# A hybrid decoder step: rotation per projection chunk, head transposes and prompt attention between the rows of other projection chunks, and 14 cache copies issued at the dense stage

## The chip, the cores and the metric

The kernel runs on one core of a Trainium2 chip. The metric is device microseconds of one execution of the whole program; less is better. All work is one launch: the engines (TensorE = PE, VectorE = DVE, ScalarE = ACT, GpSimd = POOL, SyncE = SP) each have an instruction list of their own, executed in order, and wait for one another on semaphores that the program names.

## What is computed

One layer for 256 prompt tokens and 8 decode sequences of 8 tokens each, d = 2048, all in float32:

```
q, k, v, z, gb = split_projection(h, w_in)          # 2048 -> 6144, 12 chunks of 512 columns
q, k = rope(q, pos), rope(k, pos)
att  = combine_branches([dilated_branch(q, k, v, w // d, d) for w, d in ((128,1),(512,4),(2048,16))])
conv = gb * short_conv(z_ext, w_conv)                # z = gc * u
h = layer_norm(ALPHA * h + concat(att, conv) @ w_out)
h = layer_norm(ALPHA * h + peer_ffn(h, ...))         # top-16 product keys, expert rows gathered
h + sigmoid(h @ ple_gate) * (p @ ple_proj)
```

The decode sequences attend over a cache of 2048 positions (keys and values, 64 MiB each over the 8 sequences), and the caches are written out again, moved on by 8 positions. That copy is DRAM to DRAM, 128 pieces of 1020 KB.

## The kernel before

**Weights.** A weight matrix comes in pieces of 1 MiB (512 rows by 512 columns; four pieces are one chunk of 512 output columns). SP loads piece p into one of two raw slots (`load_piece`, L391; it waits until piece p-2 has been split). ACT makes its rounded high part (`hi`, L603; it waits for the load and until PE has used piece p-2), POOL subtracts to get the low part (`low`, L543), and PE multiplies high and low parts with the activations (`split_mm`, L1502). Pieces 0 to 23 are q, k and v (`token_piece`), 24 to 47 the convolution's six chunks (`feature_piece`, 48 matmuls each), 48 to 63 are w_out, 64 to 79 the PEER queries.

**Order.** PE does the 24 pieces of q, k, v; DVE copies each chunk out (`token_copies`) and, after chunk 3, rotates q and k of whole token tiles (`rope(t)`). When DVE sets `rope_ok`, PE transposes the 16 heads of q and k (L1570 to L1579), then does the prompt attention of 8 heads (L1580 to L1609): scores, DVE's maximum, ACT's exponential, DVE's normalisation, PE's transposes, ACT's copy, PE's product with v, DVE's copy.

**Decode stage.** The 24 pieces of the convolution are spread over the 8 batches (decode sequences). Pieces 24 and 25 come first; batch b is then on PE: `batch_scores(b)` over five key parts, two pieces, `prob_transposes(b)`, `batch_outputs(b)` over five value parts. GAP[b] = 1 gives the batch a third piece, before `out_transposes(b)`; where GAP[b] = 0, `out_transposes(b)` stands behind `batch_scores(b+1)` and ahead of that batch's pieces. Cache parts (1 MiB each, ten for a batch) go through seven slots: part n is loaded once `kv_used` says that PE is done with part n-7.

The three lists that this stage depends on, as they stand before:

```
SP   (L440..L473)  w 26, 27 loaded early; next_piece() = w 28; then for each b:
                   5 parts, next_piece(), next_piece(), 5 parts, [GAP: next_piece()], 1 copy
ACT  (L680..L692)  hi 26, hi 27; then for each b:
                   exps(b), next_hi(), prob_copies(b), next_hi(), out_copies(b), [GAP: next_hi()]
PE   (L1679..L1703) pieces 24, 25; then for each b as described above
```

`out_copies(b)` (L668) brings batch b's output from PSUM, and `out_transposes(b)` (L1670) waits for it. At the end of the stage SP waits for the attention's low parts (`att_lo`, L479), reloads the tokens (L480, L481) and goes on with what is left of w_out.

**Dense stage.** After the expert rows of the prompt have been gathered and dotted (L1311, L577), one-hot matmuls build a gate matrix, and then 256 half blocks of rows of peer_v (`v_raw`, L517) are multiplied with it.

Of the kernel before, what the change touches and what calls it, by code (L numbers as in the profile page):

```python
# [8 lines left out]
DC = D - DA  # L9
# [24 lines left out]
GAP = (1, 0, 1, 1, 0, 1, 1, 1)  # L34
# [18 lines left out]
T_MID = [(t, g, g + (4 if t else 0)) for t in range(3) for g in range(4)]  # L53
OUT_BANKS = ((0, 1, 4, 5), (2, 3, 6, 7))
# [7 lines left out]
def decoder_step(nc, x_p, x_s, st_k, st_v, k_parts, v_parts, st_c, p_p, p_s, w_in, w_conv, w_out, ln1_g, ln1_b,  # L62
# [49 lines left out]
    crow = at("conv_state_rows", [2 * NB, DC], f32, 72 * KB)  # L112
# [32 lines left out]
    ptc = at("probs_T_new", [TS, 64], f32, 143 * KB + 256)  # L145
    dec = at("decode_T", [128, KT, 2 * TS], f32r, 108 * KB)
# [100 lines left out]
    subn = at("subkeys_rows", [128, 2, 128], f32, 76 * KB + 512)  # L247

    ctx = ExitStack()
    with ctx:  # L250
# [61 lines left out]
        def T_part(use, t, g, low):  # L312
            k4, (c0, r) = slice(4 * g, 4 * g + 4), TILES[t]
            if t == 0 and use != 1:
                return (dec2 if use == 2 else dec)[:, k4, TS * low:TS * (low + 1)]
# [60 lines left out]
        def _(sp):  # L376
# [58 lines left out]
            sp.dma_start(okp, qkv_p[:, :, DA:2 * DA]).then_inc(out_s, 16)  # L435
            sp.dma_start(ovp, qkv_p[:, :, 2 * DA:3 * DA]).then_inc(out_s, 16)
            for b in range(NB):
                sp.dma_start(oks[b, PAST - NS:PAST, :], qkv_s[b * NS:(b + 1) * NS, DA:2 * DA]).then_inc(out_s, 16)
# [14 lines left out]
            part, piece = [KVS], [28]  # L453
# [12 lines left out]
            for b in range(NB):  # L466
# [6 lines left out]
                copies(1)  # L473
# [126 lines left out]
        def _(act):  # L600
# [34 lines left out]
            A(thi[:, :, 0:TS], dec[:, :, 0:TS].bitcast(f32), ACT.Copy)  # L635
            A(tlo[:, :, 0:TS], dec[:, :, TS:2 * TS].bitcast(f32), ACT.Copy).then_inc(dec_T, 1)
            his(2, 24)

            for j in range(16):
                act.wait_ge(qk_T, j + 1)  # L640
                A((qs, ks)[j % 2][:, j // 2, :], PS[:, 2 + j % 6, 0:TS], ACT.Copy)
                A((qp, kp)[j % 2][:, j // 2, :], PS[:, 2 + j % 6, TS:N], ACT.Copy).then_inc(qk_ok, 1)
# [8 lines left out]
            for h in range(HEADS):  # L651
# [4 lines left out]
                A(ppt[:, e, :, :].rearrange("p a c -> p (a c)"), PS[:, 2 + e, 0:384], ACT.Copy).then_inc(s_pok, 1)  # L656

# [16 lines left out]
            nxt = [26]  # L674
# [229 lines left out]
        def _(dve):  # L904
# [18 lines left out]
            def prompt_out(h):  # L923

                dve.wait_ge(s_pv, h + 1)
                V.tensor_scalar(att[:, h, TS:N], PS[:, 4 + h % 2, 0:TP], 1.0, None, ALU.mult).then_inc(s_po, 1)
# [13 lines left out]
            def rope(t):  # L940
                r = TILES[t][1]
                hd = 2 * HEADS
                src = (qkv_s[:, 0:2 * DA] if t == 0 else qkv_p[:, t - 1, 0:2 * DA]).rearrange("p (h d) -> p h d", h=hd)
                x1, x2 = src[:, :, 0:DH // 2], src[:, :, DH // 2:DH]
                cb = cosb[0:r, t, :].unsqueeze(1).broadcast_to([r, hd, DH // 2])
                sb_ = sinb[0:r, t, :].unsqueeze(1).broadcast_to([r, hd, DH // 2])
                tm = [rtmp[0:r, j, :].rearrange("p (h d) -> p h d", h=hd) for j in range(4)]
                for j, (a, b) in enumerate(((x1, cb), (x2, sb_), (x2, cb), (x1, sb_))):
                    m = V.tensor_tensor(tm[j], a, b, ALU.mult)
                link(m)  # L950
                V.tensor_tensor(x1, tm[0], tm[1], ALU.subtract)
                link(V.tensor_tensor(x2, tm[2], tm[3], ALU.add))
# [3 lines left out]
            dve.wait_ge(acc_free, 4)  # L956
            dve.wait_ge(c2_in, 160)
# [5 lines left out]
            dve.wait_ge(acc_free, 6)  # L963
            V.memset(nmx[:, :, :], 0.0).then_inc(rope_ok, 1)
# [58 lines left out]
            for h in range(HEADS):  # L1023
# [16 lines left out]
                if h > 0:  # L1040
                    prompt_out(h - 1)
            prompt_out(HEADS - 1)
# [52 lines left out]
            u_copies(6)  # L1095
            decode_out(0)
            masked_max(1)
# [3 lines left out]
            u_copies(7)  # L1101
            normalise(2)
            decode_out(2)
            masked_max(3)
            normalise(3)
            conv_inputs(8)
            decode_out(3)
            masked_max(4)
            normalise(4)
            masked_max(5)  # L1110
            decode_out(4)
            conv_inputs(9)
            normalise(5)
            convolution()
            decode_out(5)
            masked_max(6)
# [369 lines left out]
        def _(pe):  # L1486
# [23 lines left out]
            def token_piece(pc, k, bank, bufs=W_MAIN, tiles=(0, 1, 2)):  # L1510
# [4 lines left out]
                d, th, tl, base = (dec2, thi2, tlo2, TS) if bufs is W_GATE else (dec, thi, tlo, 0)  # L1515
# [10 lines left out]
                if 2 in tiles:  # L1526
                    m.then_inc(w_used, 1)

            def feature_piece(pc, k, bank):

                pe.wait_ge(w_lo_ready, pc + 1)
                s = k % 2
                for kk in range(KP):
                    q = k * KP + kk
                    for j in range(4):
                        cc = slice(j * 128, (j + 1) * 128)
                        m = split_mm(PS[:, bank + j, 0:N], (whi[:, s, kk, cc], wlo[:, s, kk, cc]),
                                     (thi[:, q, :], tlo[:, q, :]), q == 0, q == KT - 1)
                m.then_inc(w_used, 1)
# [25 lines left out]
            for h in range(2):  # L1565
                for k in range(PPC):
                    token_piece(h * 4 + k, k, 4 * h)
            chunks(token_piece, 2, 2, True)

            pe.wait_ge(rope_ok, 1)  # L1570
            for j in range(16):
                if j >= 6:
                    pe.wait_ge(qk_ok, j - 5)
                col = (j % 2) * DA + (j // 2) * DH
                for t in range(3):
                    c0, r = TILES[t]
                    src = qkv_s[:, col:col + DH] if t == 0 else qkv_p[:, t - 1, col:col + DH]
                    m = TR(PS[:, 2 + j % 6, c0:c0 + r], src, ident[0:r, 0:r])
                m.then_inc(qk_T, 1)  # L1579
            pe.wait_ge(qk_ok, 16)  # L1580
# [8 lines left out]

            prompt_scores(0)  # L1590
            prompt_scores(1)
            pe.wait_ge(s_neg, 1)
            prompt_scores(2)
            for h in range(HEADS):
# [4 lines left out]
                pe.wait_ge(s_prob, h + 1)  # L1599
                for a in range(3):  # L1600
# [3 lines left out]
                if h >= 2:  # L1604
                    pe.wait_ge(s_po, h - 1)
                vals = lambda t: qkv_p[:, t, 2 * DA + h * DH:2 * DA + (h + 1) * DH]
                MM(PS[:, 4 + e, 0:128], vals(0), ppt[:, e, 0, :], start=True, stop=True)
                MM(PS[:, 4 + e, 128:256], vals(0), ppt[:, e, 1, :], start=True, stop=False)
# [391 lines left out]
```

## Time and profile before

| | |
|---|---|
| timed runs | 2490.1, 2494.15 and 2497.6 us; median 2494.15 |
| profiled execution | span 2482.5 us from the first to the last instruction; 11.65 us less than the median, which lies around the span |
| busy share of the span | PE 76%, DVE 69%, POOL 45%, ACT 37% |
| mean granted TensorE clock | 0.866 |
| DMA | 882.00 MB, mean 355 GB/s |

The stages in us from the span's start: q, k, v projection to 208.5; head transposes to 226.9; prompt attention to 260.5; decode stage with the convolution to 571.3; w_out to about 680; PEER queries and selection to 850; gathered prompt rows to 1530; gate matrix to 1582; peer_v with the decode rows to 2330; gate at the end. The profile's clock column gives TensorE's granted clock as a share of 2.4 GHz, so 0.50 is 1.2 GHz. A window row gives, for one stretch, the busy time of each engine with its number of instructions, the clock, the share of DMA engines that were busy, and the rate moved.

### The profile page before, as it was taken

What the parts mean: (1) busy time and instruction counts of PE and PEld (TensorE: products, weight loads), DVE (VectorE), ACT (ScalarE), POOL (GpSimd) and SP (SyncE); (2) the same over time, 40 slices, a digit from 0 to 9 for tenths busy, and PEclk for the clock granted to TensorE, in tenths of its full rate; (3) what the DMA queues carried; (4) which work ended last, traced back from release to release, by engine and by line L of the source; (5) the groups of instructions that cost most, each with busy time, mean ns of one, the idle gap of its engine ahead of it and who ended that gap; (6) DMA issues with size and microseconds to landing.
All of it is one profiled execution on the core that took longest, in us unless ns stands there. A gap on an engine that the chain in (4) does not pass through costs nothing.

```text
span 2482.5 us, 27095 instructions
## 1 busy us (share of the span) xinstructions
PE 1882.2 (76%) x10342; PEld 1559.1 (63%) x10342; DVE 1716.9 (69%) x2410; ACT 926.8 (37%) x1461; POOL 1114.4 (45%) x484
## 2 busy tenths in 40 slices
PE   6998899899959945444230323899999999999798
PEld 5885778787859734434120223777777777787676
DVE  1066232422146998987999999899898998897723
ACT  3223122223223311111470894644445444444332
POOL 3663233335626446887767884122222222220154
PEclk9998899999989977676555556999999999999899
DMA  9997999997999889999999997499999999998547
GB/s 346 390 387 271 370 414 415 384 382 268 372 345 358 319 329 373 407 421 422 421 391 393 422 421 296 183 396 382 375 389 361 357 373 372 361 383 301 211 186 262
DMA packets 131568, 882.00 MB, mean 355 GB/s; under 512 B 18962, under 2 KB 20562, under 8 KB 55540
## 3 DMA queue, kind: packets, MB, share of 16 engines
q1 hardware_dynamic: 76148, 477.65, 50.4%
q0 software_dynamic: 55296, 402.68, 40.2%
q8 instruction: 80, 1.31, 0.2%
q14 instruction: 44, 0.36, 0.0%
HBM read 871.28 MB, written 141.63 MB: 408 GB/s over the span
## 4 chain that ended last, share of the span: by engine, by line
issue 29%; PE 23%; DVE 21%; POOL 14%; DMA 11%; ACT 2%; POOLq 0%; SPq 0%; ACTq 0%; DVEq 0%
DVE expert_rows L1311 7%; PE psum L1506 7%; PE psum L1508 7%; DMA v_raw<-in_peer_v 7%; PE psum L1507 7%; POOL expert_rows L577 6%; POOL w_lo L547 6%; DMA expert_rows<-in_peer_u,experts 4%; DVE v_lo L1448 2%; DVE x_tokens L1392 2%; DVE expert_rows L1383 2%; ACT v_hi L876 1%; PE psum L1785 1%; DVE chunk_one_hot L1252 1%; DVE chunk_one_hot L1254 1%
## 5 line engine op out<-in xcount | busy, mean ns | idle before, releaser
L547 POOL TENSOR_TENSOR w_lo<-w_raw,w_hi 128x2048 fp32r<-128x2048 f32 x80 | 372.8, 4660 | 463.4 <-ACT w_hi L608 463.4
L1311 DVE SCALAR_TENSOR_TENSOR expert_rows<-expert_rows,x_tokens 128x2048 f32<-128x2048 f32 x238 | 538.5, 2289 | 49.3 <-DMA expert_rows<-in_peer_u,experts 48.3
L577 POOL DMA_INDIRECT expert_rows<-in_peer_u,experts x238 | 462.1, 1942 | 173.0 <-DVE expert_rows L1311 103.6
L1506 PE MATMUL psum<-v_hi,gate_matrix_hi 128*128 128x512 f32 x1024 | 406.5, 397 | 29.6 <-DVE v_lo L1448 29.0
L876 ACT ACTIVATE v_hi<-v_raw 128x1024 fp32r<-128x1024 f32 x256 | 271.5, 1061 | 396.9 <-DMA v_raw<-in_peer_v 314.3
L1507 PE MATMUL psum<-v_lo,gate_matrix_hi 128*128 128x512 f32 x1024 | 400.2, 391 | 0.0
L1508 PE MATMUL psum<-v_hi,gate_matrix_lo 128*128 128x512 f32 x1024 | 400.1, 391 | 0.0
L1448 DVE TENSOR_TENSOR v_lo<-v_raw,v_hi 128x1024 fp32r<-128x1024 f32 x256 | 309.7, 1219 | 74.4 <-ACT v_hi L876 73.9
L608 ACT ACTIVATE w_hi<-w_raw 128x2048 fp32r<-128x2048 f32 x80 | 153.2, 1915 | 375.0 <-PE psum L1508 278.2
L1506 PEld LDWEIGHTS psum<-v_hi,gate_matrix_hi 128*128 128x128 f32 x1024 | 192.8, 188 | 94.2 <-issue 32.7
L1785 PE MATMUL psum<-one_hot_first_gated,one_hot_second 128*128 128x128 f32 x320 | 74.7, 409 | 214.4 <-ACT one_hot_first_gated L791 210.3
L1508 PEld LDWEIGHTS psum<-v_hi,gate_matrix_lo 128*128 128x128 f32 x1024 | 193.0, 188 | 41.1
L1507 PEld LDWEIGHTS psum<-v_lo,gate_matrix_hi 128*128 128x128 f32 x1024 | 193.2, 189 | 38.0
L585 POOL DMA_INDIRECT expert_rows<-in_peer_u,experts_decode x64 | 85.6, 1337 | 287.5 <-DVE expert_rows L1383 279.5
L585 POOL DMA_INDIRECT expert_rows<-in_peer_v,experts_decode x64 | 91.8, 1435 | 270.5 <-DVE x_tokens L1392 256.1
L1506 PE MATMUL psum<-act_T_hi,w_hi 128*128 128x320 f32 x640 | 203.5, 318 | 5.8 <-DVE conv_z L981 2.0
L1785 PEld LDWEIGHTS psum<-one_hot_first_gated,one_hot_second 128*128 128x128 f32 x320 | 64.6, 301 | 224.7 <-ACT one_hot_first_gated L791 219.2
L1507 PE MATMUL psum<-act_T_lo,w_hi 128*128 128x320 f32 x640 | 200.9, 314 | 0.0
L1508 PE MATMUL psum<-act_T_hi,w_lo 128*128 128x320 f32 x640 | 200.9, 314 | 0.0
L1799 PE MATMUL psum<-identity,ansposed_expert_rows 128*128 128x128 f32 x288 | 58.6, 356 | 131.9 <-DMA ansposed_expert_rows<-in_peer_u,experts 131.2
L1392 DVE SCALAR_TENSOR_TENSOR x_tokens<-expert_rows,dots,x_tokens 128x2048 f32<-128x2048 f32 x64 | 150.1, 2345 | 0.0
L1383 DVE SCALAR_TENSOR_TENSOR expert_rows<-expert_rows,x_tokens 128x2048 f32<-128x2048 f32 x64 | 146.1, 2283 | 0.0
(329 smaller groups left out, 3372.5 us busy)
## 6 DMA issues: line engine op xcount, KB each, us to landing
v_raw<-in_peer_v SPq DMA_DIRECT2D x256, 512.0 KB, 7.1
out<-in_state_attn_k SPq DMA_DIRECT2D x64, 1020.0 KB, 10.7
out<-in_state_attn_v SPq DMA_DIRECT2D x64, 1020.0 KB, 10.9
w_raw<-in_w_in SPq DMA_DIRECT2D x48, 1024.0 KB, 8.1
cache_part<-in_k_parts SPq DMA_DIRECT2D x40, 1024.0 KB, 10.9
cache_part<-in_v_parts SPq DMA_DIRECT2D x40, 1024.0 KB, 12.5
w_raw<-in_w_out SPq DMA_DIRECT2D x16, 1024.0 KB, 7.0
w_raw<-in_peer_wq SPq DMA_DIRECT2D x16, 1024.0 KB, 7.5
```

Source lines behind the costliest of these rows:

```text
L547: nc.gpsimd.tensor_tensor(l_, r_, h_.bitcast(f32), ALU.subtract).then_inc(w_lo_ready, 1)
L577: pool.indirect_dma_start(ring[slot_of(n)][:, :], None, u_tab, bass.IndirectOffsetOnAxis(idx_p[:, t - 1, j:j + 1], 0)).then_inc(u_in[slot_ ...
L585: pool.indirect_dma_start(ring[i % DSLOT][:, :], None, u_tab if i < 64 else v_tab, bass.IndirectOffsetOnAxis(idx_d[:, i % 64:i % 64 + 1], ...
L876: A(vhi[m % HS][:, :], vrl[m % RL][:, :], ACT.Copy).then_inc(vh_ok, 1)
L1311: V.scalar_tensor_tensor(out=g, in0=g, scalar=1.0, in1=xt[:, t, :], op0=ALU.mult, op1=ALU.mult, accum_out=hdot[:, t, j:j + 1]).then_inc(u_ ...
L1383: V.scalar_tensor_tensor(out=g, in0=g, scalar=1.0, in1=ydec, op0=ALU.mult, op1=ALU.mult, accum_out=hdot[:, 0, i:i + 1]).then_inc(d_free, 1)
L1392: V.scalar_tensor_tensor(out=ydec, in0=g, scalar=hdot[:, 0, i - 64:i - 63], in1=ydec, op0=ALU.mult, op1=ALU.add).then_inc(d_free, 1)
L1448: V.tensor_tensor(vlo[m % RL][:, :], vrl[m % RL][:, :], vhi[m % HS][:, :].bitcast(f32), ALU.subtract).then_inc(vl_d, 1)
L1506: MM(out, lh, rh, start=start, stop=False)
L1507: MM(out, lh, rl, start=False, stop=False)
L1508: return MM(out, ll, rh, start=False, stop=stop)
L1785: m = MM(PS[:, build_bank(g), j * NK:(j + 1) * NK], seconds(g)[:, j, :], firsts(g)[:, j, :], start=True, stop=True)
```

## The change

It does the following:

- `rope` takes a chunk (512 columns, all three token tiles) and runs after each of the chunks 0 to 3 is copied out; `rope_ok` is set after chunk 3.
- The transposes of head j stand behind row j of the 16 rows of projection chunk 5 (`head_transposes`, two PSUM banks in turn), and ACT's copies of them between its `hi` of pieces 22 to 25.
- Pieces 24 to 27 are cut into 16 rows (`feature_rows`), and these stand between the steps of the prompt attention on PE (`next_rows`); ACT's `hi` of 26 to 29 stand behind every second head.
- The decode stage then starts with pieces 28 and 29; GAP becomes (0,0,0,0,0,0,1,1).
- Of the 22 copies that SP issued around prompt attention and in the batches, 8 stay (6 and 2) and 14 go behind the gathered prompt rows at the dense stage.
- Memory: the decode activations for the input projection, two small inputs and the value outputs' PSUM banks are placed elsewhere; DVE's order around `u_copies`, `conv_inputs` and `decode_out` is changed to suit.

The core of the diff:

```diff
-GAP = (1, 0, 1, 1, 0, 1, 1, 1)
+GAP = (0, 0, 0, 0, 0, 0, 1, 1)
@@ SP
             sp.wait_ge(rope_ok, 1)
             sp.dma_start(okp, qkv_p[:, :, DA:2 * DA]).then_inc(out_s, 16)
+            for b in range(NB):
+                sp.dma_start(oks[b, PAST - NS:PAST, :], ...)
+            copies(6)
+            sp.wait_ge(out_s, 16 * (1 + NB))
+            sp.wait_ge(qk_T, 16)
+            load_part(0)
+            load_w(26)
+            sp.wait_ge(acc_free, 6)
             sp.dma_start(ovp, qkv_p[:, :, 2 * DA:3 * DA]).then_inc(out_s, 16)
             for b in range(NB):
-                sp.dma_start(oks[b, PAST - NS:PAST, :], ...)
                 sp.dma_start(ovs[b, PAST - NS:PAST, :], ...)
-            load_w(26)
             load_w(27)
-            copies(14)
-            sp.wait_ge(out_s, 16 * (2 + 2 * NB))
-            sp.wait_ge(qk_T, 16)
-            load_part(0)
+            copies(2)
             sp.wait_ge(s_score, HEADS)
             load_part(1)
             load_part(2)
+            load_w(28)
+            load_w(29)
+            sp.wait_ge(out_s, 16 * (2 + 2 * NB))
             sp.wait_ge(s_po, HEADS)
             for n in range(3, KVS):
                 load_part(n)
-            part, piece = [KVS], [28]
+            part, piece = [KVS], [30]
...
                 if GAP[b]:
                     next_piece()
-                copies(1)
...
                 if m == 2:
+                    sp.wait_ge(u_free, len(VEC_ROWS) - 3)
+                    copies(8)
                     sp.wait_ge(x_acc, 2)
                 if m == 3:
+                    copies(6)
                     sp.wait_ge(ab_mm, GROUPS)
@@ ACT
-            his(2, 24)
-            for j in range(16): ...
+            his(2, 20)
+            for k in range(PPC):
+                for j in range(4 * k, 4 * k + 4):
+                    head_copies(j)
+                hi(22 + k, k % 2)
...
                 A(ppt[:, e, :, :]..., PS[:, 2 + e, 0:384], ACT.Copy).then_inc(s_pok, 1)
+                if e == 1:
+                    hi(26 + h // 2, (h // 2) % 2)
...
-            nxt = [26]
+            nxt = [30]
@@ DVE
             for c in range(4):
                 token_copies(c)
-            rope(1)
-            rope(2)
+                rope(c)
+            V.memset(nmx[:, :, :], 0.0).then_inc(rope_ok, 1)
             token_copies(4)
-            rope(0)
             token_copies(5)
@@ PE
+            for k in range(PPC):
+                in_piece(20 + k, k, 4, head_transposes)
             pe.wait_ge(qk_ok, 16)
...
+            def next_rows(count):
+                for _ in range(count):
+                    k, kk = divmod(rows[0], KP)
+                    feature_rows(24 + k, k, 4, kk)
+                    rows[0] += 1
             prompt_scores(0)
             prompt_scores(1)
+            next_rows(1)
             prompt_scores(2)
+            next_rows(1)
             for h in range(HEADS):
...
                 m.then_inc(s_pT, 1)
+                if h + 1 < HEADS:
+                    next_rows(1)
                 pe.wait_ge(s_pok, h + 1)
...
+                if h + 1 < HEADS:
+                    next_rows(1)
-            pe.wait_ge(s_po, HEADS)
-            pe.wait_ge(dec_T, 1)
-            done = [24]
+            done = [28]
             next_feature()
             next_feature()
+            pe.wait_ge(s_po, HEADS)
             for b in range(NB):
```

## Rows read from the trace of the kernel before

**Rows 1.** Window of decode stage: us, busy (count) per engine, clock, DMA share, GB/s
```profile
260.00:575.00 315.00, 288.77 (x2841) 244.47 (x2842) 92.38 (x244) 78.22 (x93) 107.82 (x23) 0.95 0.94 383
```

**Rows 2.** Windows: projection chunk 5, head transposes, prompt attention, pieces 24 and 25
```profile
178.00:208.60 30.60, 29.26 (x128) 23.57 (x127) 29.60 (x14) 7.57 (x4) 19.35 (x4) 1.00 0.68 261
211.60:226.90 15.30, 14.70 (x49) 7.53 (x49) 0.00 (x0) 7.97 (x32) 3.71 (x1) 0.50 0.70 229
226.90:260.50 33.60, 22.91 (x105) 15.89 (x105) 24.35 (x105) 10.32 (x24) 0.00 (x0) 0.80 1.05 365
260.50:275.30 14.80, 14.80 (x83) 14.80 (x84) 1.43 (x14) 1.92 (x1) 2.85 (x1) 0.81 0.89 303
```

**Rows 3.** Windows of batches: b1's scores, pieces, transposes, outputs; then two whole batches
```profile
321.60:326.30 4.70, 4.70 (x98) 2.89 (x97) 0.23 (x1) 1.70 (x1) 2.92 (x1) 1.00 1.03 436
326.30:340.60 14.30, 14.30 (x102) 14.30 (x99) 6.96 (x21) 3.33 (x2) 6.29 (x2) 1.00 1.00 419
340.60:343.10 2.50, 2.44 (x23) 2.24 (x21) 0.00 (x0) 0.02 (x1) 0.00 (x0) 1.00 1.01 419
343.70:348.90 5.20, 5.20 (x94) 2.64 (x98) 0.00 (x0) 2.15 (x3) 0.87 (x1) 1.00 1.01 413
389.90:424.70 34.80, 34.17 (x359) 29.43 (x362) 9.12 (x30) 9.52 (x12) 13.83 (x3) 1.00 1.01 422
424.70:451.90 27.20, 26.57 (x307) 22.08 (x310) 7.18 (x22) 7.23 (x7) 9.22 (x2) 1.00 1.01 419
```

**Rows 4.** SP's queue in time: start, us, issues of b0 and b1
```profile
289.88 0.43 SPq L395 DMA_DIRECT2D w_raw<-in_w_in  x1
...
322.71 2.05 SPq L425 DMA_DIRECT2D cache_part<-in_v_parts  x3
325.31 1.19 SPq L425 DMA_DIRECT2D cache_part<-in_k_parts  x2
327.98 12.67 SPq L395 DMA_DIRECT2D w_raw<-in_w_in  x2
344.78 2.06 SPq L425 DMA_DIRECT2D cache_part<-in_k_parts  x3
```

**Rows 5.** ACT in time: high parts of pieces 29 and 32, output copies of b1
```profile
309.97 1.91 ACT L608 ACTIVATE w_hi<-w_raw 128x2048 fp32r<-128x2048 f32 x1 [0.83 <-DMA w_raw<-in_w_in]
...
346.04 1.91 ACT L608 ACTIVATE w_hi<-w_raw 128x2048 fp32r<-128x2048 f32 x1 [2.10 <-DMA w_raw<-in_w_in]
348.92 1.54 ACT L671 ACTIVATE decode_out<-psum 16x256 f32<-16x256 f32 x4 [0.97 <-PE psum L1665]
```

**Rows 6.** The page's costliest groups: the low part of a weight piece
```profile
L547 POOL TENSOR_TENSOR w_lo<-w_raw,w_hi 128x2048 fp32r<-128x2048 f32 x80 | 372.8, 4660 | 463.4 <-ACT w_hi L608 463.4
```

**Rows 7.** DMA issues from 260 to 575 us: count, KB each, median us to landing
```profile
w_raw<-in_w_out SPq DMA_DIRECT2D x3, 1024.0 KB, 6.0
```

**Rows 8.** Windows: PE at the return from a wait
```profile
290.00:306.00 16.00, 16.00 (x100) 16.00 (x101) 7.05 (x22) 3.34 (x2) 4.63 (x1) 0.89 1.02 422
```

**Rows 9.** SP, ACT and PE in time: the end of the decode stage
```profile
539.78 22.71 SPq L395 DMA_DIRECT2D w_raw<-in_w_out  x3
576.20 0.40 SPq L480 DMA_DIRECT2D x_tokens<-in_x_prompt  x1
...
574.20 1.90 ACT L608 ACTIVATE w_hi<-w_raw 128x2048 fp32r<-128x2048 f32 x1
...
574.69 0.50 PE L1521 MATMUL psum<-w_hi,decode_T 128*128 128x512 f32 x1 [3.11 <-DVE act_T_lo L1129]
```

**Rows 10.** DVE in time at the third row from the end, and the gap's window
```profile
1521.99 2.29 DVE L1311 SCALAR_TENSOR_TENSOR expert_rows<-expert_rows,x_tokens 128x2048 f32<-128x2048 f32 x1 [0.18 <-DMA expert_rows<-in_peer_u,experts]
...
1545.00:1582.00 37.00, 27.59 (x183) 24.07 (x181) 27.56 (x102) 33.30 (x83) 0.00 (x0) 0.91 0.04 14
```

**Rows 11.** DVE in time: the first two products of the rotation
```profile
151.11 5.10 DVE L949 TENSOR_TENSOR rope_products<-qkv_prompt,rope_cos 128x1024 f32<-128x1024 f32 x1
156.13 1.21 DVE L949 TENSOR_TENSOR rope_products<-qkv_prompt,rope_sin 128x1024 f32<-128x1024 f32 x1
```

More of the change, by code:

```diff
@@ L314, in T_part @@
             if t == 0 and use != 1:
-                return (dec2 if use == 2 else dec)[:, k4, TS * low:TS * (low + 1)]
+                return (dec2 if use == 2 else dec0)[:, k4, TS * low:TS * (low + 1)]
             if use == 2:
@@ L938, in token_copies, with rope @@
                 V.tensor_tensor(qkv_s[:, cc], qkv_s[:, cc], PS[TS:128, 4 * (c % 2), :], ALU.add).then_inc(acc_free, 1)
[L940 to L949, printed above, removed]
+            def rope(c):
+                hd = 4
+                cc = slice(c * CW, (c + 1) * CW)
+                dve.wait_ge(acc_free, c + 1)
+                halves, products = [], []
+                for t in range(3):
+                    r = TILES[t][1]
+                    src = (qkv_s[:, cc] if t == 0 else qkv_p[:, t - 1, cc]).rearrange("p (h d) -> p h d", h=hd)
+                    x1, x2 = src[:, :, 0:DH // 2], src[:, :, DH // 2:DH]
+                    cb = cosb[0:r, t, :].unsqueeze(1).broadcast_to([r, hd, DH // 2])
+                    sb_ = sinb[0:r, t, :].unsqueeze(1).broadcast_to([r, hd, DH // 2])
+                    tm = [rtmp[0:r, j, 256 * t:256 * (t + 1)].rearrange("p (h d) -> p h d", h=hd) for j in range(4)]
+                    for j, (a, b) in enumerate(((x1, cb), (x2, sb_), (x2, cb), (x1, sb_))):
+                        m = V.tensor_tensor(tm[j], a, b, ALU.mult)
+                    halves.append((x1, x2))
+                    products.append(tm)
@@ L950, in rope @@
                 link(m)
-                V.tensor_tensor(x1, tm[0], tm[1], ALU.subtract)
-                link(V.tensor_tensor(x2, tm[2], tm[3], ALU.add))
+                for (x1, x2), tm in zip(halves, products):
+                    V.tensor_tensor(x1, tm[0], tm[1], ALU.subtract)
+                    m = V.tensor_tensor(x2, tm[2], tm[3], ALU.add)
+                link(m)
             for c in range(4):
                 token_copies(c)
-            dve.wait_ge(acc_free, 4)
-            dve.wait_ge(c2_in, 160)
@@ L1525, in token_piece, with feature_rows @@
                                          (whi[:, s, kk, :], wlo[:, s, kk, :]), q == 0, q == KT - 1)
-                if 2 in tiles:
+                    if kk == KP - 1 and 2 in tiles:
+                        m.then_inc(w_used, 1)
+                    if between is not None:
+                        between(q)
+            def feature_rows(pc, k, bank, kk):
+                if kk == 0:
+                    pe.wait_ge(w_lo_ready, pc + 1)
+                s, q = k % 2, k * KP + kk
+                for j in range(4):
+                    cc = slice(j * 128, (j + 1) * 128)
+                    m = split_mm(PS[:, bank + j, 0:N], (whi[:, s, kk, cc], wlo[:, s, kk, cc]),
+                                 (thi[:, q, :], tlo[:, q, :]), q == 0, q == KT - 1)
+                if kk == KP - 1:
                     m.then_inc(w_used, 1)
             def feature_piece(pc, k, bank):
-                pe.wait_ge(w_lo_ready, pc + 1)
-                s = k % 2
                 for kk in range(KP):
[L1534 to L1539, printed above, removed]
+                    feature_rows(pc, k, bank, kk)
             def chunks(piece, cc0, pairs, free0):
@@ L1564, in _, with in_piece, head_transposes @@
             pe.wait_ge(small_ok, 2)
[L1565 to L1573, printed above, removed]
+            def in_piece(pc, k, bank, between=None):
+                token_piece(pc, k, bank, dm=dec0, between=between)
+            def head_transposes(j):
+                if j == 0:
+                    pe.wait_ge(rope_ok, 1)
+                if j >= 2:
+                    pe.wait_ge(qk_ok, j - 1)
                 col = (j % 2) * DA + (j // 2) * DH
```

69 lines of the change are left out of this document (42 added, 27 removed).

## The prediction

> **What bounds the kernel now.** I read the window by stage first. In the decode stage the DMA engines are busy 0.94 of 315 us at 383 GB/s and PE is busy 288.8 us [rows 1]: both are nearly full, so the question is what the new order does to either. Then I read the batches. A batch with two pieces takes 27.2 us with PE busy 26.6; one with three takes 34.8 with 34.2 [rows 3]. The rate in a full batch is 419 to 422 GB/s, so 1 MiB takes 1.0486 MB / 0.42 = 2.5 us. Last I read SP's queue beside ACT's list, since the diff shifts one against the other. Piece 29 is issued at 289.88 and its high part starts at 309.97, released by that very load: 20.1 us. Piece 32 is issued at 327.98 and released at 346.04: 18.1 us. Both stand behind five cache parts [rows 4, 5]. A piece with nothing queued ahead lands in 6.0 us [rows 7]. So a weight load inside a batch needs 18 to 20 us, and the kernel stands this because the piece is used a batch later.
>
> **The lead that is lost.** This is the step that decides. Count how far SP is ahead of ACT. Before: SP has issued up to w 28 when the batches start, and ACT takes 26 and 27 first; in batch b = 0 ACT takes 28 and 29, and 29 was issued behind b0's first five parts. After: SP has issued up to w 30, but four more pieces have been used, so ACT takes 30 and 31 first, then 32 and 33 in b0. SP issues 31 and 32 in b0 and 33 only in b1, behind five parts that wait for all of `batch_scores(1)`. In general: ACT's order is prob_copies(b-1), hi(31+2b), out_copies(b-1), exps(b). The load w(31+2b) is issued after `batch_scores(b)` ends. And since GAP is now 0, PE stands after `batch_scores(b)` at `out_transposes(b-1)`, which needs out_copies(b-1), with both pieces of the batch queued behind it. So in batches 1 to 6 PE ends its scores and waits for a load that is only then issued. Nothing on PE covers it.
>
> The period, from the start of one `batch_outputs` (0) to the next:
> - Outputs take 5.2 [rows 3]. Their first freed slot lets SP issue a part at 1.1 (343.7 to 344.78) [rows 3, 4].
> - The DMA queue is empty by then, so that part lands at 1.1 + 6.0 (bounds 4.5 to 6.0; I take 5.5, as the row's median is not of an idle queue alone) = 6.6, and the rest at 2.5 us each.
> - Scores start at 5.2 at 0.9 a part; two parts are there, the third at 6.6, the fourth at 9.1, the fifth at 11.6; they end at 12.9, not at 9.9.
> - The parts after them and the piece make eleven transfers in all: w lands at 6.6 + 10 x 2.5 = 31.6, that is 18.6 after its issue at 13.0, which is what the rows show for five parts ahead [rows 4, 5].
> - hi 1.9 to 33.6, out_copies 1.5 to 35.2 [rows 5], out_transposes 0.5 to 35.7, two pieces 14.3 to 50.0, transposes 2.5 and a gap of 0.6 to the next outputs [rows 3]: 53.1.
> - PE has then idled some 22 us. The stretch after an earlier stall had a mean clock of 0.89 over 16.0 us against 14.3 for the same two pieces at 1.00 [rows 3, 8]: +1.7. Period 55 (51 to 57).
>
> The low part (4.7 us [rows 6]) is hidden behind the first piece.
>
> The Trainium skill bears on the clock term (TensorE: Matmul & The Clock Gate, section "HAM oscillation"): a loop whose bursts are parted by transfer waits starts every burst at the lower clock. The rows of the stall agree in direction, with 1.7 us; if the rule held through a whole batch, the time would be that of the third rival.
>
> **The start.** Chunk 5 takes 30.6 us; the transposes between its rows add 14.7 us at the 0.50 clock that they had alone, half of it at 1.00, where that chunk runs [rows 2]. It begins at 178.0, so it ends at 216 to 223. Prompt attention had 22.9 us of PE work at a clock of 0.80, so 18.5 to 22.9, and the four pieces add 4 x 7.15 = 28.6 [rows 2, 3]: 47 to 52 us, ending at 264 to 276 with eight heads and pieces 24 to 27 done. The waits of the old stage (33.6 against 22.9 busy) are filled; that is what the change gains here. Pieces 28 and 29 take 14.3. Parts 3 to 6 start only when attention ends, but land within those 14.3 us. I take 280 for the start of the scores, near the lower end because the rows are dense, against 275.3 before. Scores to 284.7; w 31 is behind five parts: first landing 281 + 6, then 5 x 2.5 = 299.5; high and low parts 6.6 to 306; piece 31 to 313.3; transposes and gap: outputs of b0 start at 316.5, with 1.7 for the clock 318.
>
> **The end.** Six periods of 55 bring the outputs of b6 to 648. There w 45 follows five parts (1.1 + 5.5 + 12.5 = 19.1); hi, out_copies and transposes to 24; scores 4.7; w 46 behind the last three parts lands at 38, its low part is ready at 45; piece 46 to 52; transposes, gap, outputs 5.2, out_copies, out_transposes and piece 47: 70. With the clock the stage ends at 648 + 72 = 720 against 571.3: **+149**.
>
> **w_out.** Before, SP has pieces 48 to 50 issued from 539.78, and PE starts 48 at 574.69 and goes on with 49 at 582 [rows 9]. After, GAP's sum falls from 6 to 2 and SP has issued only 48 when it waits for `att_lo`; 49 follows the token reload at 576.2, as the 3.5th MiB: 576.2 + 6.0 + 2.5 x 2.5 = 588.5, high and low parts 6.6: 595. That is **+13**, bounds 0 (if tokens overtake nothing) to 16.
>
> **What I cost at nothing.** The 14 copies at the dense stage are 14 x 2.5 = 35 us of DMA. They are issued once DVE is at the third row from the end (1522), and the 37 us from 1545 to 1582 move 14 GB/s [rows 10]: idle DMA covers them. If that cover failed they would cost up to 35; if they slow the last two rows, 5. I take 0. Taking them out of the decode stage frees 35 us of DMA there, but DMA no longer bounds it (12 transfers, 30 us, in 55). Rotation per chunk has the same elements in 72 smaller instructions; a product took 1.21 us free and 5.10 while POOL held it up [rows 11], so a chunk's share of about 20 us lies within the next chunk's 30. Bounds for the projection: 0 to 4 us, where POOL is held up in turn; I take 0, inside the start's spread.
>
> **Sum.** The span 2482.5 + 149 + 13 = 2644.5; with the 11.65 us that the median of the runs shows around the span, 2656.
>
> **Rivals.**
> 1. *The DMA relief wins: faster.* Place: the batches; price: 14 transfers and the filled attention. If w(31+2b) were there by the end of `batch_scores(b)`, PE alone would need 280 + 6 x 27.2 + 2 x 34.8 = 513, and DMA 264 + 96 x 2.5 = 504, some 25 more for the last part's products: 529 against 571, and +13 at w_out: 2465. For it: the DMA is what stalls PE before [rows 1]. Against: the lists above. It decides from the point where w lands 3.4 us (hi and out_copies) before the scores end, so where it is issued a batch earlier; even a landing at the moment of issue leaves 6 x 18.6 plus some 30 at both ends off the forecast, 2515.
> 2. *The load overtakes the parts.* With 6.0 us from issue to landing [rows 7] in place of 18.6, a period is 42.5 and the tail shorter by 9: 2656 - 6 x 12.5 - 9 - 8 at the start = 2564. Against: rows 4 and 5.
> 3. *The clock stays low through every batch.* The two pieces of 14.3 at 1.00 would take up to twice that, but weight loads and waits limit it; at half of that loss, +7 less the 1.7 counted, over eight batches and the attention's rows (+10): 2656 + 42 + 10 = 2708. For it: 0.50 in the transposes and 0.89 after a stall [rows 2, 8]. Against: 1.00 in all busy batches [rows 3].
> 4. *The stage's walls hide more than I see*, so that nothing measurable is left: 2494.
>
> **How the numbers follow.** Forecast 0.72 (own range 2615 to 2700), load overtakes 0.08, clock 0.08, relief 0.10, nothing 0.02. The predicted time is 2656. The 8-in-10 range holds the forecast, the clock case and the overtaking case: 2560 to 2715; what is left out is the relief and the ends. Within 0.3% (what a measurement of this kernel can tell from no change, 7 us) is 0.02, faster 0.10, slower 0.88.
>
> **What would show it.** In the profile after: ACT's wait for `w_raw<-in_w_in` (longest 20 us) ahead of the high part in each of b1 to b6; PE idle some 22 us ahead of `out_transposes`, released by ACT's output copy; periods near 55; DMA share in the stage near 0.6; the stage ending near 720; the wait at piece 49 of w_out; a full DMA from 1525 past the gap with the builds unmoved relative to their start. I am wrong if PE goes from scores to pieces without that wait, or if periods are under 40.

## The result and the profile after

The changed kernel takes 2679.1 us (median of 4 runs, 2672.8 to 2683.5) against 2494.2 for the kernel before: a ratio of 1.0751, 95% interval 1.0727 to 1.0775, so 185 us slower. The prediction was 2656, in a range of 2560 to 2715. Where the 185 us arise, from the two traces (us from the start of the span):

| mark | before | after | difference |
|---|---|---|---|
| `exps` of batch 0 start (ACT) | 293.5 | 314.7 | +21.2 |
| `exps` of batch 7 start | 541.7 | 707.1 | +165.4 |
| decode stage ends (last feature piece) | 571.3 | 739.6 | +168.3 |
| first sum of w_out (DVE) | 604.1 | 788.4 | +184.2 |
| first expert row | 872.6 | 1054.7 | +182.1 |
| last expert row | 1526.9 | 1714.7 | +187.8 |
| first expert value | 1580.6 | 1769.3 | +188.7 |
| last expert value | 2319.5 | 2518.2 | +198.7 |

Of the 185 us, 168 are there when the decode stage ends. The two executions traced differ by 199 us in span, 14 more than the medians; the last line's extra 10 us is of the size of the spread between runs of one kernel (see the end), and is not shown to be the change's.

From the page of the kernel after, the slices that cover the stage are the fifth to the eleventh (67 us each). Both PE and the DMA engines fall to about half:

```profile
PE   7998754466679698344423022389999999999798
PEclk9999887777889899676665555699999999999899
DMA  9998466545469997999999999979999999998747
```

The windows of the kernel after (columns as in [rows 1, 3]) are the whole stage, two of its periods, and the stretch after a stall cut in two:

```profile
260.00:760.00 500.00, 301.01 (x2775) 251.87 (x2773) 124.92 (x284) 78.42 (x99) 99.46 (x22) 0.78 0.54 218
332.00:387.70 55.70, 29.68 (x306) 24.45 (x306) 8.74 (x22) 7.42 (x10) 9.16 (x2) 0.79 0.56 227
387.70:442.90 55.20, 30.31 (x306) 24.57 (x306) 10.69 (x30) 7.50 (x11) 9.18 (x2) 0.75 0.56 229
...
369.00:375.00 6.00, 6.00 (x30) 6.00 (x30) 4.71 (x8) 0.55 (x1) 2.29 (x1) 0.64 0.00 0
375.00:385.00 10.00, 10.00 (x70) 10.00 (x70) 0.00 (x0) 1.92 (x1) 4.63 (x1) 1.00 0.01 2
```

DMA share 0.56 where it was 1.01 [rows 3], PE busy 30 of 55 us where it was 26.6 of 27.2. While PE works on its two pieces (369 to 385) almost nothing is transferred (0 and 2 GB/s): engine and queue take turns. One period in SP's queue, the answer to [rows 4]; then the same on ACT, the answer to [rows 5]:

```profile
333.62 2.05 SPq L427 DMA_DIRECT2D cache_part<-in_k_parts  x3
336.90 3.78 SPq L427 DMA_DIRECT2D cache_part<-in_v_parts  x5
343.15 2.82 SPq L427 DMA_DIRECT2D cache_part<-in_k_parts  x2
346.01 0.97 SPq L397 DMA_DIRECT2D w_raw<-in_w_in  x2
```

```profile
331.92 0.49 ACT L682 ACTIVATE probs_T_old<-psum 128x384 f32<-128x384 f32 x1 [14.02 <-PE psum L1705]
...
364.77 1.91 ACT L618 ACTIVATE w_hi<-w_raw 128x2048 fp32r<-128x2048 f32 x1 [31.99 <-DMA w_raw<-in_w_in]
366.59 1.52 ACT L689 ACTIVATE decode_out<-psum 16x256 f32<-16x256 f32 x4
368.13 1.42 ACT L678 ACTIVATE decode_scores<-decode_scores,neg_row_max 128x1344 f32<-128x1344 f32 x1
...
387.73 0.49 ACT L682 ACTIVATE probs_T_old<-psum 128x384 f32<-128x384 f32 x1 [7.50 <-PE psum L1705]
```

The piece is issued at 346.01, ACT has stood for 32 us when it arrives, and the copies of the outputs (366.59) stand behind it. PE waits for exactly those copies:

```profile
344.51 1.07 PE L1688 MATMUL psum<-cache_part,q_padded 128*32 128x256 f32 x16 [1.42 <-DMA cache_part<-in_k_parts]
368.16 1.06 PE L1733 MATMUL psum<-identity,decode_out 128*128 128x32 f32 x4 [22.36 <-ACT decode_out L689]
```

The waits of the whole stage (260 to 760; us in total, times, longest):

```profile
ACT w_hi L618 <- DMA w_raw<-in_w_in: 262.7, 11, 32.4
...
PE psum L1733 <- ACT decode_out L689: 140.0, 8, 22.4
```

### The profile page after: what moved, and what is told of

It reads as the page before. It is cut to its first block, busy times and chain, and to the rows that moved or that the text cites. A ratio compares the mean times of both kernels' runs of the same rounds, so it can differ in the third digit from the quotient of the medians.

```text
span 2681.6 us, 27127 instructions
## 1 busy us (share of the span) xinstructions
PE 1894.0 (71%) x10342; PEld 1571.6 (59%) x10342; DVE 1759.6 (66%) x2464; ACT 924.4 (34%) x1461; POOL 1116.8 (42%) x484
## 4 chain that ended last, share of the span: by engine, by line
issue 31%; PE 24%; DVE 19%; POOL 12%; DMA 11%; ACT 2%; POOLq 0%; SPq 0%; ACTq 0%; DVEq 0%
DMA v_raw<-in_peer_v 7%; PE psum L1530 7%; PE psum L1532 7%; PE psum L1531 7%; DVE expert_rows L1335 6%; POOL expert_rows L587 6%; POOL w_lo L557 5%; DMA expert_rows<-in_peer_u,experts 4%; DVE v_lo L1472 2%; DVE x_tokens L1416 2%; DVE expert_rows L1407 1%; PE psum L1545 1%; PE psum L1546 1%; ACT v_hi L894 1%; DVE chunk_one_hot L1276 1%
## 5 line engine op out<-in xcount | busy, mean ns | idle before, releaser
L1530 PE MATMUL psum<-act_T_hi,w_hi 128*128 128x320 f32 x640 | 210.6, 329 | 22.4 <-POOL w_lo L557 20.9
## 6 DMA issues: line engine op xcount, KB each, us to landing
out<-in_state_attn_k SPq DMA_DIRECT2D x64, 1020.0 KB, 10.5
w_raw<-in_w_in SPq DMA_DIRECT2D x48, 1024.0 KB, 10.5
```

The lines of the kernel that those rows point to most:

```text
L1530: MM(out, lh, rh, start=start, stop=False)
```

## The experiments

Each is timed beside the kernel before on the same chip; ratios are to that kernel, with 95% intervals. Periods in this section run from the `exps` of one batch to the `exps` of the next, over the first six; in the kernel before they are 31 to 40.

**1. The lead restored.** In SP's program of the changed kernel, three pieces ahead of the batches instead of one:

```
-            next_piece()
+            for _ in range(3):
+                next_piece()
             for b in range(NB):
```

> The changed kernel with the lead of the loads restored: SP issues three pieces (30, 31, 32) instead of one ahead of the batch loop, so it stands one piece ahead of ScalarE's list as in the kernel before; nothing else differs. Theory (the lead that is lost): the 32 us waits of the rounding for w_raw go, the periods fall from 55 to 27 (35 in the two batches that still have a third piece), the decode stage ends near 540 instead of 739, w_out no longer waits for piece 49 (its first sum some 33 us after the stage's end), and the kernel takes 2450 to 2485 us: the relief of the DMA queues then shows. Rival (slow clock or the moved prompt work, not the lead): the periods stay above 40 and the time above 2560 us. Rival (the fuller stage is no faster without its copies): 2485 to 2505 us.

Measured: 2499.3 us, ratio 1.0032 (1.0014 to 1.0051). The one line gives back 180 of the 185 us, with everything else of the change in place, so the lost lead is what costs them. The waits for w_raw are all but gone from ACT's list (six left, 19.5 us, 15.8 of them ahead of the first batch). But the gain that I expected on top did not come (the second rival, 2485 to 2505 us, holds it): the periods fall to 32 to 38, not to 27. The rows of PE, then SP, for one of them:

```profile
426.10 1.07 PE L1689 MATMUL psum<-cache_part,q_padded 128*32 128x256 f32 x16 [1.24 <-DMA cache_part<-in_k_parts]
428.58 1.93 PE L1689 MATMUL psum<-cache_part,q_padded 128*32 128x256 f32 x16 [1.41 <-DMA cache_part<-in_k_parts]
431.06 1.93 PE L1689 MATMUL psum<-cache_part,q_padded 128*32 128x256 f32 x16 [0.55 <-DMA cache_part<-in_k_parts]
```

```profile
399.50 15.42 SPq L397 DMA_DIRECT2D w_raw<-in_w_in  x2
419.06 2.05 SPq L427 DMA_DIRECT2D cache_part<-in_k_parts  x3
422.33 5.23 SPq L427 DMA_DIRECT2D cache_part<-in_v_parts  x5
```

The last three K parts of a batch can be asked for only when the V parts of the batch before are used (419.06). In the kernel before, the third piece of a GAP batch covered their landing; now PE stands there: from the first `exps` to the last it waits 20.5 us for K parts, where it waited 7.1 before.

**2. Half of the lead.** Two pieces ahead instead of three.

> The changed kernel with two pieces (30, 31) ahead of the batch loop: half of the lost lead is given back. Theory: the second rounding of each batch no longer waits across the batch, but the first one still waits for a piece issued behind five cache parts in its own batch, and the copies of the probabilities stand behind it, so a period of 36 to 47, between the 55 of the changed kernel and the 27 to 35 of the kernel before, and 2530 to 2600 us in all. If the lead isn't the cause: 2660 to 2690 us, as the changed kernel.

Measured: 2519.4 us, ratio 1.0120 (1.0085 to 1.0154); periods of 34 to 37. Less than I expected. ACT still waits for a load in every batch (128 us in all), but most of the 14.4 us shown here lies beside the two pieces that PE has ready (14.3 us [rows 3]) and its transposes. PE is done with these at 416.8 and then stands 4.75 us for the copies of the probabilities; over seven batches that is 20.1 us:

```profile
419.00 1.91 ACT L619 ACTIVATE w_hi<-w_raw 128x2048 fp32r<-128x2048 f32 x1 [14.41 <-DMA w_raw<-in_w_in]
420.93 0.49 ACT L683 ACTIVATE probs_T_old<-psum 128x384 f32<-128x384 f32 x1
```

So the price is not proportional to the number of pieces: the first one given back returns 160 us, the second 20. What counts is how much work PE has that doesn't hang on the late load.

**3. The cause alone, in the kernel before.** Its lead cut by two, all else as it was:

```
-            load_w(27)
             copies(14)
...
-            part, piece = [KVS], [28]
+            part, piece = [KVS], [27]
...
-            next_piece()
             for b in range(NB):
```

> The kernel before with the lead alone cut by two pieces: piece 27 is not loaded ahead of the cache copies and the one piece ahead of the batch loop goes, so 26 is the last piece in flight when the batches begin; everything else is as before. Theory: the periods of 27 and 35 become 53 to 60 (a rounding waits some 30 us for w_raw in each batch), the stage ends 170 to 220 later, w_out waits for its second piece, 2650 to 2720 us. Rival (what slows the changed kernel is the moved prompt work or the clock): 2490 to 2540 us.

Measured: 2712.0 us, ratio 1.0880 (1.0845 to 1.0916), periods of 55 to 72. The old order of the prompt work, with the old GAP, is slower still with the lost lead than the new; neither the moved work nor the changed GAP is needed for the loss. A batch with a third piece shows two such waits on ACT, one ahead of the output copies and one ahead of the exponentials:

```profile
468.34 1.91 ACT L606 ACTIVATE w_hi<-w_raw 128x2048 fp32r<-128x2048 f32 x1 [18.44 <-DMA w_raw<-in_w_in]
470.16 1.52 ACT L669 ACTIVATE decode_out<-psum 16x256 f32<-16x256 f32 x4
492.98 1.91 ACT L606 ACTIVATE w_hi<-w_raw 128x2048 fp32r<-128x2048 f32 x1 [21.30 <-DMA w_raw<-in_w_in]
494.79 1.40 ACT L658 ACTIVATE decode_scores<-decode_scores,neg_row_max 128x1344 f32<-128x1344 f32 x1
```

**4. ACT's list with one pair exchanged.** In the changed kernel, the output copies ahead of the second rounding:

```
                 prob_copies(b)
-                next_hi()
                 out_copies(b)
+                next_hi()
```

> The changed kernel with one pair of ScalarE's list exchanged in every batch: the copies of the batch's outputs stand ahead of the second rounding instead of behind it. It tells what part of the wait goes through these copies to TensorE. Theory: the period keeps the landing of the late load and loses only what PE does between the copies and that piece (the out-transposes and one feature piece, 5 to 8 us): 47 to 50 instead of 55, 2625 to 2645 us. If the wait of TensorE for the copies is the whole cost: periods of 27 to 35 and 2470 to 2510 us. If the copies play no part: 2670 to 2690 us.

Measured: 2648.2 us, ratio 1.0615 (1.0578 to 1.0652), periods of 51, one above the bound that I gave, and 3 us above its range of times. The exchange gives back 31 of the 185 us. PE no longer waits for the copies, but up to 18.6 us for the low part of the piece that is late; ACT still waits up to 26.4 us for it. The wait at `out_transposes` was where the stall showed, not what made it.

**5. The place instead of the count.** In the changed kernel, still one piece ahead, both loads of a batch ahead of its first five parts:

```
-                next_parts()
                 next_piece()
                 next_piece()
+                next_parts()
                 next_parts()
```

> The changed kernel, still with one piece ahead of the batch loop, but in each batch SP issues the two weight pieces ahead of the first five cache parts instead of behind them. It tells whether it is the count of pieces ahead or their place behind the five parts. Theory (the place): the piece that ScalarE waits for is issued at the end of the batch before, not after the next batch's scores; it lands some 15 us later behind five parts that stand ahead of it, about 20 us of the wait are left before the copies of the outputs: a period of 40 to 44 instead of 55, 2560 to 2595 us. If only the count matters: periods of 55 and 2670 to 2690 us. If the place is all of it: 34 to 36 and 2495 to 2530 us.

Measured: 2586.9 us, ratio 1.0394 (1.0369 to 1.0419), periods of 42.5 to 43.9, as expected. In the batch shown the load is issued at 408.36, at the start of that batch's scores and not after their end, and its high part starts 14.2 us later; 19.6 us of the 32 us wait are left:

```profile
402.80 0.21 ACT L684 ACTIVATE probs_T_new<-psum 64x64 f32<-64x64 f32 x1
422.59 1.91 ACT L618 ACTIVATE w_hi<-w_raw 128x2048 fp32r<-128x2048 f32 x1 [19.58 <-DMA w_raw<-in_w_in]
424.41 1.52 ACT L689 ACTIVATE decode_out<-psum 16x256 f32<-16x256 f32 x4
```

The place alone returns 92 of the 185 us, so the count of pieces ahead is not all of it: the wait shrinks as the load is issued earlier, and the time with it.

**6. The relief alone.** The kernel before with only the 14 copies moved (8 stay ahead of the batches, none in them, 8 and 6 at the dense stage as in the change).

> The kernel before with nothing changed but the place of 14 cache copies: 6 of the 14 ahead of the batches and the one in each of the 8 batches are issued at the dense stage instead (8 beside the last expert rows, 6 in the gap). It asks what the relief of the DMA queues is worth by itself. Theory after the run with three pieces ahead (restored lead gave back 180 of 187 us, but no gain came out): the decode stage of the kernel before keeps TensorE busy for 289 of 315 us, so the relief can give back at most some 10 of the 26 us of idle time, and the 8 copies beside the last expert rows cost 5: 2482 to 2497 us. Rival (the stage is bound by the queues, each copy of 2.5 us counts): 2455 to 2470 us.

Measured: 2488.0 us, ratio 0.9991 (0.9975 to 1.0007): no net change, but the trace shows a gain and a cost. The periods stay (31 to 39): PE is busy 225.5 us of the 240 from 300 to 540, as it was before (224.7), and the eight copies taken out of the batches return only 2 us (246.2 from the first `exps` to the last, for 248.2). The six taken out ahead of the batches return more: the batches begin 8.6 us earlier (`exps` of batch 0 at 284.95), and 10.6 us of gain are there at w_out (593.56), 9.5 at the first expert row. The copies beside the last rows then take 6.4 of them (last row at 1523.8 against 1526.9), the gap 2.4, and at the first expert value 0.7 is left:

```profile
284.95 1.42 ACT L662 ACTIVATE decode_scores<-decode_scores,neg_row_max 128x1344 f32<-128x1344 f32 x1 [6.30 <-DVE neg_row_max L1073]
...
593.56 1.88 DVE L1150 SCALAR_TENSOR_TENSOR x_tokens<-x_tokens,psum 64x512 f32<-64x512 f32 x3 [20.97 <-PE psum L1510]
...
1523.76 2.29 DVE L1313 SCALAR_TENSOR_TENSOR expert_rows<-expert_rows,x_tokens 128x2048 f32<-128x2048 f32 x1 [5.78 <-DMA expert_rows<-in_peer_u,experts]
```

**7. The copies at the dense stage left out**, in the kernel of experiment 1; 14 of the 128 pieces of the caches are not written.

> The changed kernel with three pieces ahead of the batch loop, and the 14 copies of the dense stage left out altogether (14 of 128 copied blocks of the caches are not written). It prices the copies at the gap. Theory: they cost only what the eight beside the last expert rows take, some 5 us, so 2492 to 2496 against the 2499 with them. If they cost nothing: 2498 to 2501. If they are not hidden: 2460 to 2470 us.

Measured: 2495.0 us, ratio 1.0017 (0.9997 to 1.0037), 4 us less than with them; in the traces the rows end 6.6 us earlier relative to their start (654.3 against 660.9). The difference of the medians is no larger than the intervals allow, so the time doesn't settle it; the longer rows and the wait of the last one (6.2 us in experiment 1) are what shows the cost.

**8. The two pieces split.** The kernel of experiment 1, its first piece issued before the wait for the end of the prompt attention, and in batches 0 to 5 one piece behind the outputs:

```
                 next_feature()
-                next_feature()
+                if GAP[b]:
+                    next_feature()
                 prob_transposes(b)
                 batch_outputs(b)
+                if not GAP[b]:
+                    next_feature()
```

(on ACT the second rounding stands behind `out_copies(b)` in these batches).

> The changed kernel with three pieces ahead, the first of them (30) issued before the wait for the end of the prompt attention, and in the batches 0 to 5 one of TensorE's two feature pieces moved behind the batch's outputs (ScalarE's second rounding behind the copies of the outputs accordingly). Theory: in the run with three pieces ahead TensorE stands 6 to 7 us in each period of 34 for K parts that can be asked for only when V parts are used; the piece that stands behind the outputs covers their landing, as the third piece of a batch did in the kernel before: periods of 30 to 32, TensorE's wait of 4 us for the low half of piece 30 goes too, 2470 to 2485 us. Rival (the periods of 34 are the transfer of 12 pieces and parts itself): 2492 to 2500 us.

Measured: 2473.6 us, ratio 0.9932 (0.9913 to 0.9950): faster than both kernels, by 0.7% against the kernel before. Periods of 28.8 to 31.1. First the whole run of batches in the kernel of experiment 1, then in this one:

```profile
298.70:541.90 243.20, 217.63 (x2223) 178.96 (x2224) 81.59 (x209) 55.73 (x73) 74.71 (x17) 0.93 0.94 379
```

```profile
298.50:514.20 215.70, 204.05 (x2199) 164.30 (x2198) 72.73 (x209) 56.14 (x72) 68.78 (x16) 0.98 1.01 414
```

The same batches in 27.5 us less. Part of it is the start: PE no longer waits 4.3 us for the low part of piece 30, which is issued earlier. Over the five periods from the `exps` of batch 1 to that of batch 6 (169.3 and 150.9 us) PE stands idle 20.3 us in experiment 1 and 9.4 here, and it is busy 149.0 us at a mean clock of 0.93 and 141.6 at 0.98: some 11 of the 18.4 us are waits, the other 7 are the clock. Now the DMA is full (1.01) and bounds the period: 12 MiB at 2.5 us are 30. Experiment 1's 34 were neither full transfer nor full PE, but a piece in the wrong place.

**9 and 10. The copies of the split kernel in other places.** In the first of the two, two copies ahead of the wait for the last scores, two behind piece 30, ten in the gap. In the second, all 14 in the gap at piece 3.

> The same split of the feature pieces, and four of the 14 moved copies back in the holes that the DMA queues have during the prompt attention (two more ahead of the wait for the last scores, two behind piece 30); the other 10 go to the gap at the dense stage, none beside the last expert rows. Theory: 5 us less than the kernel with the split alone, 2465 to 2480 us. If the copies in the holes delay the parts behind them: no less than with the split alone, or up to 5 us more.

> The kernel with the split feature pieces and three pieces ahead, with all 14 copies in the gap at the dense stage (at its piece 3) and none beside the last expert rows. In the run with four of them in earlier holes, the ten in the gap left the expert rows and the first expert value where they stand without copies (654 us of rows, 54 us on to the first value), while eight beside the last rows had cost 6.5 us. Theory: 5 to 7 us less than the split alone (2473.6 us): 2465 to 2470 us. If 14 are too many for the gap (35 us of transfer from about 1520 us of the run): the first value comes up to 10 us later and the time is 2473 to 2480 us.

Measured: 2474.8 us, ratio 0.9934 (0.9918 to 0.9950), and 2469.9 us, ratio 0.9931 (0.9909 to 0.9953). The expert rows run undisturbed in both: from first to last start 655.1 and 655.9, against 660.9 with eight copies beside the last rows and 654.3 before the change. First the kernel before, then the one, then the other:

```profile
L1311 DVE SCALAR_TENSOR_TENSOR expert_rows<-expert_rows,x_tokens x238: 2283/2291/2294, 872.6 to 1526.9; 128x2048 f32<-128x2048 f32 x119
```

```profile
L1339 DVE SCALAR_TENSOR_TENSOR expert_rows<-expert_rows,x_tokens x238: 2282/2291/2294, 854.6 to 1509.7; 128x2048 f32<-128x2048 f32 x119
```

```profile
L1338 DVE SCALAR_TENSOR_TENSOR expert_rows<-expert_rows,x_tokens x238: 2283/2291/2295, 848.2 to 1504.1; 128x2048 f32<-128x2048 f32 x119
```

The four copies in the earlier holes cost more than they saved there: the first w_out sum came at 587.3, against 576.7 for the split alone and 579.2 with all in the gap (these two do the same up to that point, so 2.5 us is what single traces differ by). By the medians the last kernel is the fastest of all, by 3.7 us against the split alone, but the ratios to the kernel before are the same (0.9931 and 0.9932), so that lead is not shown.

## Why the prediction held, and where its terms were off

**The mechanism was right.** The lead that is lost is the cause: restoring it in the new kernel returns 180 us, cutting it in the old one costs 220. The periods of the kernel after, 55.8, 55.2, 56.8, 55.5, 55.0 and 54.9, answer to the predicted 55. The steps, counted from the start of the outputs of batch 0 (332.51): first freed slot reissued at 1.1 (predicted 1.1), fifth key part used at 12.0 (11.6), scores end at 13.3 (12.9), piece issued at 13.5 (13.0), its high part at 32.3 (31.6), out_transposes at 35.7 (35.2), outputs again at 55.8 (55). These periods are between the starts of ACT's `probs_T_old`, from batch 0 on. One of the signs was too short: I gave ACT's longest wait as 20 us, and it was 32.4. The load itself took 18.8 us (18.6 forecast); but ACT stands from its copies of the probabilities on, 13 us before the piece is issued.

**The clock term** was 1.7, measured 1.9: the two pieces took 16.2 us against 14.3 [rows 3], the first 6 us at a granted clock of 0.64, the rest at 1.00; in the next four periods the first 6 us had 0.51 to 0.73. The clock's two levels are 1.2 and 2.4 GHz, so 0.64 is a mean over mostly the lower one. The rule of the Trainium skill (TensorE: Matmul & The Clock Gate, "HAM oscillation"), that bursts parted by waits each begin at the lower clock, agrees with these rows; that a whole batch runs at it, the third rival, is not borne out: from 375 to 385 the clock is 1.00.

**The start was mis-sized: +149 for the stage was +168.** I let the scores of batch 0 begin at 280; they began at 293.0. The chunk with the transposes ended at 219.7, inside 216 to 223. But the attention with its rows took 57 us (219.7 to 276.8) where I had 47 to 52: I added the work of both and took its waits as filled. The window and the waits of PE there, in the kernel after:

```profile
222.00:277.60 55.60, 44.59 (x291) 41.97 (x291) 41.12 (x108) 17.09 (x28) 18.52 (x5) 0.94 0.68 255
```

```profile
PE psum L1659 <- DVE row_max L1063: 6.4, 3, 2.4
PE psum L1628 <- DVE neg_row_max L1044: 2.9, 1, 2.9
PE psum L1665 <- ACT prompt_probs_T L672: 1.7, 2, 1.2
```

PE's work was 44.6 us, less than I had put; the miss is all in the 11 us that PE idles, 9.3 of them for DVE's part of the softmax and 1.7 for ACT's copy behind it (DVE is busy 41 of the 55.6 us). ACT also waited 4.5 us for piece 26. Pieces 28 and 29 then took 16.3, not 14.3. From there on the chain was as forecast: piece 31 issued at 297.94, high part at 312.89 (15.0 after the issue; I had 14.8 to its landing), outputs of batch 0 at 332.5 for 318. Six periods added 3 us, the end of the stage 2.

**w_out: +13 was +16.** Piece 49 is issued behind the token reload, as forecast; SP and ACT, then PE, the answers to [rows 9]:

```profile
744.19 0.40 SPq L487 DMA_DIRECT2D x_tokens<-in_x_prompt  x1
...
745.19 18.60 SPq L397 DMA_DIRECT2D w_raw<-in_w_out  x3
```

```profile
756.93 1.91 ACT L618 ACTIVATE w_hi<-w_raw 128x2048 fp32r<-128x2048 f32 x1 [14.64 <-DMA w_raw<-in_w_out]
```

```profile
763.58 0.77 PE L1545 MATMUL psum<-w_hi,decode_T 128*128 128x512 f32 x1 [10.52 <-POOL w_lo L557]
```

The high part came 12.7 us after the reload was issued (12.3 by my sum), and PE's wait is 10.5 us. The rest of the 16 is PE's clock, which I had not counted here: piece 48 took 10.4 us (742.68 to 753.06, granted clock 0.71) for the 7.3 that I had put, and piece 49 starts slowly again (first matmul 0.77 us; 0.62 over 763.58 to 771.00). The wait of 3.1 us ahead of piece 48 is in both traces, and in the kernel before the clock behind it was 1.00; why it fell here is not shown.

**The copies at the dense stage: 0 was 6.** The case I had bounded at 5 is what happened: the eight copies slow the last rows. SP and DVE in the kernel after, the answers to [rows 10]:

```profile
1703.76 2.46 SPq L391 DMA_DIRECT2D out<-in_state_attn_k  x4
1706.26 2.52 SPq L391 DMA_DIRECT2D out<-in_state_attn_v  x4
...
1728.34 2.52 SPq L391 DMA_DIRECT2D out<-in_state_attn_v  x4
```

```profile
1714.69 2.29 DVE L1335 SCALAR_TENSOR_TENSOR expert_rows<-expert_rows,x_tokens 128x2048 f32<-128x2048 f32 x1 [5.99 <-DMA expert_rows<-in_peer_u,experts]
```

The gather of the very last row lands behind them. In the gap itself 14 copies cost at most 2.4 us (experiment 10: 56.1 us from the last row to the first value, against 53.7 before), and ten cost nothing (53.6 in experiment 9).

**The rotation: 0 to 4, measured about 3** (the last chunk of the projection ended at 219.7 after 16 rows of 2.42 us, so it began at 181 where it began at 178). A chunk's rotation takes 14 us, within the next chunk's 30. Two of its instructions, the first product and one of the sums or differences, take 4 to 5 us each where the others take 0.41, as in [rows 11]; POOL's low part runs from 60.50 to 65.09 beside the product shown:

```profile
61.16 4.22 DVE L972 TENSOR_TENSOR rope_products<-qkv_decode,rope_cos 64x256 f32<-64x256 f32 x1
65.30 0.41 DVE L972 TENSOR_TENSOR rope_products<-qkv_decode,rope_sin 64x256 f32<-64x256 f32 x1
```

**Around the span: 11.65 was 1.9** (2683.51 for the execution, 2681.6 its span). I read the distance of before's span from the median of its runs as a fixed cost; most of it was that the profiled execution was one of the faster ones. The errors add up to +19 for the stage, +3, +6 and -10, or 2674 of the 2679 measured. That the last one took 10 of the other 28 us off is luck.

**The relief that I would have expected in place of the stall** is smaller than the rival of 2465 us had it, and it was paid back elsewhere. With the lead whole, the change is worth +0.3%. By experiment 6 the copies in the batches were nearly free (2 us for eight), since PE bounded the batches; the six ahead of the batches did cost 8.6 us, and the dense stage took about as much again. In the changed kernel, moved out, the copies leave holes: the DMA share in experiment 1 is 0.39, 0.71 and 0.24 in the three 10 us from 250 to 280, where it was 1.04, 1.11 and 0.80, because SP's list waits there for the last scores and then for the end of the prompt attention. The split, which puts PE's work where the parts are late, is the only one of these edits that turned the freed transfers into a gain in time.

## What to carry to other kernels

When work moves across the start of a loop, count in each queue which load is the last one issued and which one its consumer takes first: two loads of lead were worth 180 us here, and one line restores them. A wait costs by what stands behind it in the order of its engine and by whether the next engine has anything that doesn't hang on it: of the two loads, the first brought back 160 us and the second 20. Before you move transfers out of a busy stage, ask what bounds the stage and what they will meet where they go: eight copies moved out of batches that PE bounds returned 2 us, six moved from ahead of them 8.6, and the dense stage took that back.

## What the runs showed of the hardware that I had not expected

- The stage of the expert values has more than one duration, whatever the order ahead of it: 738.9 us in the trace before and in that of experiment 10, 741 to 746 in those of experiments 2 and 5 to 8, 748.6 to 750.8 in the traces of the change and of experiments 1, 3, 4 and 9. One kernel's runs spread by more than that (2482 to 2503 us for the kernel before). With one trace of each kernel, a difference of this size in that stage can't be laid to an edit, and what makes it stays open.
- Eight copies of 1020 KB, issued from 11 us before the last expert row started, delayed that row by 6.0 us and the two rows before it by nothing (their waits are 0.19 and 0.17 us, as before). In experiments 1 and 6 the same eight cost that row 6.2 and 5.8 us.
